# Four weight sums of every second unit of the down projection on VectorE instead of GpSimd

## The edit

For the odd ones of the units 19 to 43 (13 units), VectorE makes all four sums. In the order of its work they stand behind the residual addition of the same piece after which GpSimd made them: `weight_sums` of unit r behind product 7 of unit r - 2, `last_weight_sum` of unit r behind product 4 of unit r - 2, ahead of VectorE's operand split there. GpSimd makes those of the other units as before. The functions on VectorE's side exist already, for the units going up.

```diff
+    def on_vector(r):
+
+        return NPAIR + 1 < r < NU - NDP and (r - NPAIR) % 2 == 1
...
 # gpsimd, feed()
                 for x in U.pieces_after.get(n, ()):
                     piece_lo(x)
                     of, product = U.order[x]
-                    if product == 2 and of > NPAIR:
+                    if product == 2 and of > NPAIR and not on_vector(of):
                         last_weight_sum(of)
-                    elif product == 5 and NPAIR <= of < NU - 1:
+                    elif product == 5 and NPAIR <= of < NU - 1 and not on_vector(of + 1):
                         weight_sums(of + 1)
...
 # vector, feed()
                     add_chain(r, m)
+                for x in U.pieces_after.get(n, ()):
+                    of, product = U.order[x]
+                    if product == 2 and on_vector(of):
+                        last_weight_sum(of)
+                    elif product == 5 and on_vector(of + 1):
+                        weight_sums(of + 1)
                 if r < NPAIR:
```

## The program it belongs to

```python
x = x + jnp.square(jax.nn.relu(_rms_norm(x, g_mlp) @ w_up)) @ w_down      # w_up 1024 x 4096, w_down 4096 x 1024
```

## Baseline

| | |
|---|---|
| time, median of 3 | 2099.41 us (2098.07 to 2099.43) |
| profiled execution: time, span | 2101.13 us, 2099.3 us |
| busy share: TensorE, VectorE, ScalarE, GpSimd | 98%, 57%, 43%, 37% |
| GpSimd busy of 50 us, 1700 to 1950 us | 45.88 to 46.47 us |
| chain that ended last | TensorE 81%, GpSimd 8%, VectorE 3%, DMA 3% |
| TensorE idle before strips of the down projection's weights | 15.0 us, of it 7.7 us put down to GpSimd's low halves |

### Profiler output for the unedited kernel

One profiled execution on the slowest core, in us unless ns is written; L12 is line 12 of the kernel. 1 busy time (PEld: TensorE's weight loads), 2 busy tenths in 40 slices (PEclk: granted clock), 3 DMA queues, 4 the chain that ended last, 5 costly groups with the idle time before them and its releaser, 6 DMA issues.

```text
span 2099.3 us, 35570 instructions
## 1 busy us (share of the span) xinstructions
PE 2048.8 (98%) x14196; PEld 2016.0 (96%) x14196; DVE 1192.0 (57%) x1794; ACT 905.1 (43%) x1593; POOL 780.4 (37%) x594
## 2 busy tenths in 40 slices
PE   8999999999999999999999999999999899999998
PEld 6999999999999999999999999999999899999998
DVE  7433565564564542677722434767676667777654
ACT  6444354454453232666711224534343544444531
POOL 0111101111111222222231224555555799999831
PEclk9999999999999999999999999999999999999999
DMA  8124324324324212111111133243435654444132
GB/s 290 54 87 160 102 85 176 111 76 176 110 91 179 93 36 71 39 46 47 41 49 43 59 115 123 91 165 129 154 137 177 207 165 163 154 144 144 54 141 82
DMA packets 87510, 239.89 MB, mean 114 GB/s; under 512 B 11163, under 2 KB 23687, under 8 KB 85779
## 3 DMA queue, kind: packets, MB, share of 16 engines
q1 hardware_dynamic: 87348, 237.64, 33.8%
HBM read 185.21 MB, written 54.76 MB: 114 GB/s over the span
## 4 chain that ended last, share of the span: by engine, by line
PE 81%; POOL 8%; DVE 3%; DMA 3%; ACT 2%; issue 2%; SPq 0%; POOLq 0%; ACTq 0%; DVEq 0%
PE ps L1737 26%; PE ps L1150 23%; PE ps L1791 21%; POOL dn_lo L2185 5%; PE ps L1204 2%; DMA dn_raw<-w_ds 2%; PE ps L1188 2%; PE ps L1229 1%; PE ps L1250 1%; PE ps L1220 1%; POOL dn_raw L2203 1%; DMA pe_dram<-pe_stage 1%; POOL dn_sum L2196 1%; PE ps L1161 1%; PE ps L1162 1%
## 5 line engine op out<-in xcount | busy, mean ns | idle before, releaser
L1150 PE MATMUL ps<-act_lo,w_hi 128*128 128x352 f32 x1056 | 352.4, 334 | 2.7 <-ACT pe_stage L311 2.7
L1150 PE MATMUL ps<-act_hi,w_lo 128*128 128x352 f32 x1056 | 341.6, 324 | 0.0
L1150 PE MATMUL ps<-act_hi,w_hi 128*128 128x352 f32 x1056 | 340.9, 323 | 0.0
L736 POOL TENSOR_TENSOR w_lo<-w_raw,w_hi 128x1024 fp32r<-128x1024 f32 (+1 forms) x44 | 110.4, 2509 | 615.6 <-ACT w_hi L748 615.6
L2167 POOL TENSOR_TENSOR w_lo<-w_raw,w_hi 128x1024 fp32r<-128x1024 f32 (+1 forms) x54 | 133.3, 2469 | 379.8 <-ACT w_hi L1853 379.8
L1150 PEld LDWEIGHTS ps<-act_lo,w_hi 128*128 128x128 f32 x1056 | 199.9, 189 | 3.4 <-ACT pe_stage L311 3.0
L1150 PEld LDWEIGHTS ps<-act_hi,w_hi 128*128 128x128 f32 x1056 | 200.9, 190 | 0.0
L1150 PEld LDWEIGHTS ps<-act_hi,w_lo 128*128 128x128 f32 x1056 | 199.8, 189 | 0.0
L1791 PE MATMUL ps<-op_lo,dn_hi 128*128 128x264 f32 x896 | 185.0, 288 | 15.0 <-POOL dn_lo L2185 7.7
L1791 PE MATMUL ps<-op_lo,up_hi 128*128 128x264 f32 x896 | 183.6, 286 | 4.9 <-issue 3.9
L2338 DVE TENSOR_TENSOR x_res<-x_res,ps 128x528 f32<-128x528 f32 x208 | 141.5, 699 | 75.9 <-PE ps L1791 74.3
(11 more groups left out here) (321 smaller groups left out, 4470.6 us busy)
## 6 DMA issues: line engine op xcount, KB each, us to landing
hid_raw<-hid_dram SPq DMA_DIRECT2D x56, 528.0 KB, 4.0
w_raw<-w_qkv SPq DMA_DIRECT2D x36, 512.0 KB, 4.6
hid_dram<-hid_stage SPq DMA_DIRECT2D x16, 1056.0 KB, 5.0
up_raw<-w_us SPq DMA_DIRECT2D x32, 512.0 KB, 6.4
dn_raw<-w_ds SPq DMA_DIRECT2D x64, 256.0 KB, 4.1
hid_dram<-hid_stage SPq DMA_DIRECT2D x16, 792.0 KB, 3.5
kcache<-kc SPq DMA_DIRECT2D x16, 512.0 KB, 4.0
vcache<-vc SPq DMA_DIRECT2D x4, 2048.0 KB, 9.0
```

The lines of the kernel that those rows point to most:

```text
L736: pool.tensor_tensor(w_lo[:, b % 2, 0:nk], w_raw[:, b % 2, 0:nk], w_hi[:, b % 2, 0:nk].bitcast(F32), ALU.subtract).then_inc(S["wlo"], 1)
L1150: ins = pe.matmul(pj[c][:, 0:CH], w[:, b % 2, k], x[:, k, c * CH:(c + 1) * CH], start=k == 0 and x is act_lo, stop=k == KD - 1 and w is w_lo)
```

## A guess before measuring

TensorE was taken to bound the kernel going down. Stalls of about 0.5 us in 13 units (6.5 us), less perhaps 2 us from lighter GpSimd, gave +4.5 us: 2104 us, range 2095 to 2113.

## Timing with the edit

Slower: a run takes 0.52% more time than it did.

The changed kernel takes 2109.77 us (median of 6 runs, 2107.39 to 2115.98), the kernel before 2099.42 us (6 runs beside it): 10.4 us more, a ratio of 1.0052 with an interval of 1.0038 to 1.0067. The profiled execution after is the slowest of its six runs (2115.98 us, span 2114.2 us), so its waits stand for a run some 6 us above the median.

The account below looks back on a forecast made before the run.

Parts of the forecast that it names:

- GpSimd is not what TensorE waits for: Going down, GpSimd over 90% busy only looks like the culprit; near 1778 VectorE was late; the four 0.73 us sums are off TensorE's path.
- Lighter GpSimd gives back perhaps 2 us: With fewer sums on GpSimd, VectorE's operand differences wait less for it, a gain of perhaps 2 us.
- The rival: GpSimd's lateness causes the waits from 1700 to 1850; most of 9 us returns, 2092 us; faster by over 0.2% had 0.23.
- A sum takes 0.41 us on VectorE: Estimate for one weight sum moved to VectorE, from 0.70 us for 528 elements and 1.26 us for 1056.
- An odd unit stalls about 0.5 us: Three sums delay product 5's residual, needed by product 3: 0.1 to 0.5 us, up to 0.7 more; 13 units, 6.5 us.
- The last sum costs about nothing: On VectorE it replaces a GpSimd sum that the operand difference waited out, so about no added time.

## Looking back

### Why the prediction came out right, and what it mis-sized

The main cause of the measured 10.4 us: the change puts the three sums ahead of the residual addition of product 5, with which VectorE empties the PSUM banks that product 3 writes next, one piece (1.46 us) later. In front of that addition VectorE now waits for GpSimd's low half and then works for 1.7 us, of which about 0.54 us is one sum held up by GpSimd's next difference. With the same sums one place later in VectorE's order, behind that addition, the kernel took 2102.0 us (ratio 1.0009) instead of 2109.8. With the waits left at the first place, and all sums on GpSimd, it took 2101.8 us, with only the three sums on VectorE there 2113.4 us (ratio 1.0057). So it is the wait and the sums together, in front of that addition.

- *GpSimd is not what TensorE waits for, so relieving it brings nothing by itself.* Right. GpSimd's busy time fell from about 46 us to between 32 and 37 us of 50, and the time rose.
- *Lighter GpSimd gives back perhaps 2 us.* Not shown. Small waits of 0.16 to 1.26 us between 1764 and 1822, 3.2 us together in the kernel before, were 0.8 us after, apart from those behind the sums. But with the three sums one place later, which lightens GpSimd as much in sums, such waits are still 3.9 us from 1767 to 1825; so the 2.4 us may as well come from the new stalls, in which the other engines catch up.
- *The rival, that the waits put down to GpSimd are its lateness and 9 us of them come back, for 2092 us.* Wrong. The version that frees GpSimd and keeps the three sums out of the way gave no gain either, 2102.0 us. Its price was also a little off: the forecast took 3.4 and 2.2 us as lost in the two stretches that it read, and its own pace of 410 matmuls in 50 us gives 3.0 and 1.8.
- *A sum takes 0.41 us on VectorE.* Right: 0.42 us undisturbed.
- *An odd unit stalls about 0.5 us.* This is the term that was mis-sized. It was made of 0.1 to 0.5 us for the wait and the sums, and up to 0.7 us more where GpSimd's next difference gets between the sums, and the second part was given next to no weight. It came in nine of the last ten units, and these stall 0.82 to 1.15 us, 8.8 us together; the one unit without it shows no listed stall. Both parts were sized well, the frequency was not.
- *Not in the sum: the first units.* There GpSimd is late and with it the raw weights; VectorE idles 5.35, 3.10 and 2.12 us. Net of the waits that the kernel before had in the same stretch, this adds 4.4 us in the profiled execution. Leaving these three units to GpSimd gave back 3.5 us (2106.3 us).
- *Not in the sum: slower matmuls.* Behind the longest wait they cost about 2 us more in the profiled execution.
- *The last sum costs about nothing.* Not so by itself. With the three others back on GpSimd, the last sum alone took the kernel to 2107.9 us, since then VectorE waits for GpSimd's low half of product 2 ahead of the operand difference and the residual of product 6; with it one place later the ratio was 1.0010. Beside the other three it adds nothing that the runs can tell, as the three alone cost as much as all four.

In idle time of TensorE the profiled executions give 8.8 + 4.4 - 2.4 = 10.8 us, near the 10.4 us of the two lists; how the median run divides its 10.4 us no trace shows. The forecast of +4.5 us had the sign, the place and the mechanism, and less than half of the size; a range of 18 us covered the rest.

The Trainium skill ("PSUM — Partial Sum Buffer", section "Engine vs sequencer instructions") says that VectorE's queue is strictly first in, first out. The trace agrees: the residual of product 5, whose strip had ended by 1853.7, starts at 1855.29, right behind the sums.

### What to carry to other kernels

An engine that empties PSUM for TensorE should be given extra work behind the additions that are needed soon, and a wait for a slower engine ahead of them is to be avoided: look for how many pieces later each result is needed, and put the new work where that distance is longest. Work that another engine's can lengthen should be priced at its lengthened time when a stall hangs on it: here 0.96 us instead of 0.42, in nine units of ten. Freeing GpSimd, 92% busy, brought nothing here, since the strips waited for something else; a releaser's name in a list of waits is to be held against the time at which that engine was really done. Where an engine with a queue of work ahead is tied to another by a new semaphore, count what the other's lateness is at the start of the stage too, not only in its steady part.

### What the runs showed of the hardware that was not expected

- VectorE's sum of 128x256 elements takes 0.42 us, and longer where a GpSimd operation that began first overlaps it. In the traces of the changed kernel and of the version with the three sums one place later, between 1665 and 1950, every sum begun while a GpSimd operation ran takes 0.79 to 0.98 us, and every sum begun ahead of one 0.41 to 0.43 us. The residual additions, with one input in PSUM, stay at 0.70 us. The Trainium skill ("SBUF — State Buffer", section "Who interferes with whom") says that a VectorE instruction with two SBUF inputs contends with a GpSimd instruction that reads SBUF. The trace agrees: the sum that starts at 1854.41 ends at 1855.37, 0.29 us after GpSimd's difference, which ran from 1854.23 to 1855.08.
- After the idle time of 4.75 us TensorE's matmul pairs take 0.64 us instead of 0.40, from 1676.65 to 1680.61. The granted clock, a mean over both levels (1.2 and 2.4 GHz), reads 0.69 from 1670 to 1680. That stall so cost 1.8 us on top of itself (from 1676.65 to 1680.61 nine starts 0.44 us apart instead of 0.24). Behind the wait of 2.50 us at 1723.60 pairs take 0.64 us too, from 1725.19 to 1728.27, as in the kernel before behind its wait of 2.41 us, from 1678.42 to 1681.50. Busy time of the changed kernel from 1670 to 1680:

```profile
1670.00:1680.00 10.00, 5.25 (x29) 5.07 (x29) 4.96 (x6) 3.11 (x6) 3.74 (x6) 0.69 0.50 170
```
